# The gate of the embeddings of the last two blocks: eight block products against seven

## The chip, the cores and the metric

The kernel runs on 1 core of one Trainium2 chip. The metric is the device time of one execution in microseconds (us), as the median of several runs. A profile of one execution shows what each engine did: TensorE (PE) with its weight loads (PEld), VectorE (DVE), ScalarE (ACT), GpSimd (POOL), and the issue of transfers by SyncE (SP).

## The reference, cut to what matters

The kernel computes one layer of a streaming encoder for 2048 frames and 32 more, in blocks of 416 columns. The part that the change touches is the last line of `finish_layer`:

```python
def finish_layer(h, att, cv, p, w_out, g_ffn, w_gate_up, w_down, g_ple, w_ple_gate, w_ple_proj):
    h = h + jnp.concatenate([att, cv], axis=-1) @ w_out
    u = rms_norm(h, g_ffn)
    gate, up = jnp.split(u @ w_gate_up, 2, axis=-1)
    h = h + (jax.nn.silu(gate) * up) @ w_down
    g = jax.nn.sigmoid(rms_norm(h, g_ple) @ w_ple_gate)
    return h + g * (p @ w_ple_proj)
```

h has 1024 channels (8 tiles of 128), `w_ple_gate` is 1024 x 1024, p has 256 channels (2 tiles). Every product is made in float32 out of three passes: each operand is split into a high part (rounded to fp32r) and a low part (what is left), and high x high, high x low and low x high are summed. So one 128 x 128 weight tile against one 128 x 416 tile costs three matmuls.

## The kernel before, in words

Work is done block by block by `finish`; the last two blocks (A and B in what follows) are done together by `last_pair`, which shares every weight piece between them. `pair_pieces` (L1584) writes the order of the work out by hand as a list of units; unit n uses weight piece n, a 128 x 512 tile (12 matmuls) or 128 x 256 (6 matmuls). The up and gate products of the feed-forward part already use seven block products instead of eight (P1 to P7, after Strassen and Winograd): the two halves of the input channels and the two blocks form a 2 x 2 matrix, pairs of weight tiles another, and four of the seven products (P6, P3, P7, P5; `SUMMED`) use sums of weight tiles that POOL has made earlier and stored in `w_gu_sums`. The units at the end are

- `A m 4` and `A m 5` for m = 0 to 7: the rest of the down product of block A (12 and 6 matmuls), with `P7`, `P4` of the last hidden tile mixed into the first of them. The order is P3 (last), P7, A 0 4, P4, A 1 4, A 2 4, A 0 5, A 1 5, A 2 5, A 3 4, A 3 5, A 4 4, and so on;
- `B m 4` and `B m 5`: the same for block B;
- for each block e and each m: `G` twice (one half of the input channels each, 12 matmuls) and `E` (the projection of p, 6 matmuls): L1606 to L1609. This is 2 x 8 x 24 = 384 matmuls of gate and 96 of projection.

Every engine runs the same list in order, and an instruction that waits holds all behind it on its engine:

- SP, at its iteration n, issues `low_load(n + 4)` (L1887; it waits until PE has done unit n, for the low part's tile is one of four) and `raw_load(n + 6)` (L1871; it waits until ACT has cast piece n + 3, and for a summed piece until DVE has made its low part, since there are three raw tiles). Low parts of plain weights lie ready in DRAM; low parts of summed ones are made by DVE (`low`, L2180). All of this goes through SP's one queue.
- ACT, at iteration n, casts piece n + 3 to its high part (`piece_high`, L1642) and then does the unit's own work: squares for the norm after `A m 5` and `B m 5` (`square`, L1951, which waits for DVE's eviction), the high part of a normed tile (`high`, L1961) at the places `pa_at` (L2621), the square root (`root`, L1957), the sigmoid of a gate.
- DVE, at iteration n, first does what unit n - 1 left (`after`, L2129: the sum of squares, the low part of a normed tile), then `low(n + 2)`, then the scaling of a normed tile (`scaled`, L2089), then the eviction of unit n (L2276 for A and B; L2285 and L2288 for a gate times a projection, plus h).
- PE starts a unit when its high part is cast and its low part is there, and waits for a free PSUM bank. After unit `B 0 5` it does the matmul with ones that sums block A's squares (`norm`, L2300), for which DVE must have added the squares of all eight tiles of A.

The embeddings p of the two blocks are loaded at `A 3 4` and `B 0 4` and split by ACT (`p_high`, L1965) and DVE (`p_low`, L2174). The output of a unit E is stored by SP at the next unit (`y_store`, L1901).

## Time and profile before

| what | value |
|---|---|
| time, median of 3 runs | 2628.63 us (2628.45 to 2631.33) |
| time of the profiled execution | 2627.26 us |
| its span, first to last instruction | 2625.5 us |
| granted TensorE clock, mean | 0.999 |
| busy: PE, DVE, ACT, POOL | 99%, 69%, 47%, 18% |
| bytes moved | 675.05 MB, 257 GB/s over the span |
| last pair's A and B units and gates | about 2471 to 2621 us of the span |

The profile has a timeline by engine (start, duration, engine, line, operation, tiles, count, and in brackets the idle time before it and what ended it), groups of instructions by line and shape (busy time, mean ns of one, idle time before), stretches of time with the busy time of each engine, and the transfers with the median time from issue to landing. A row "x12" merges twelve instructions. A row "SPq" is the issue of a transfer, not the transfer.

### The profile page before, as it was taken

The page shows a single profiled execution, that of the slowest core. Times are in us where ns is not written, and L with a number is a line of the kernel's source. Part 1 is how long each engine was busy: PE and PEld are TensorE (multiplying, and loading weights), DVE is VectorE, ACT ScalarE, POOL GpSimd, SP SyncE. Part 2 cuts the span into 40 slices and gives each one's busy share as a digit, 9 for nine tenths or more (in the row PEclk, how much of TensorE's full clock was granted, in tenths as well). Part 3 has the DMA queues.
Part 4 walks back from the last instruction along what each step waited for, and adds up shares of the span by engine and source line. Part 5 has one row for each costly group of instructions (what it writes and reads, how often), then busy time and mean ns, then how long its engine had stood idle before and what let it go on. Part 6 is the DMA issues. An engine that isn't in the chain of part 4 may idle for free.

```text
span 2625.5 us, 40468 instructions
## 1 busy us (share of the span) xinstructions
PE 2603.7 (99%) x14408; PEld 2543.1 (97%) x14408; DVE 1808.7 (69%) x3307; ACT 1224.8 (47%) x2244; POOL 467.4 (18%) x513
## 2 busy tenths in 40 slices
PE   9999999999999999999999999999999999999999
PEld 8999999999999999999999999999999999999999
DVE  4555568988978888777766877788438655665452
ACT  5444367777764323443334443333436443443453
POOL 6222200000001333222332333332200000000000
PEclk9999999999999999999999999999999999999999
DMA  5667798888667898898898898888885555555677
GB/s 202 213 215 237 245 358 260 273 275 262 220 222 244 293 304 284 290 344 287 309 322 303 292 323 308 310 320 315 294 326 173 168 164 158 172 163 168 193 241 237
DMA packets 316115, 675.05 MB, mean 257 GB/s; under 512 B 36588, under 2 KB 172652, under 8 KB 315372
## 3 DMA queue, kind: packets, MB, share of 16 engines
q1 hardware_dynamic: 297676, 609.55, 70.0%
q0 software_dynamic: 18240, 62.93, 6.7%
q8 instruction: 116, 1.90, 0.3%
q14 instruction: 83, 0.68, 0.1%
HBM read 514.28 MB, written 160.10 MB: 257 GB/s over the span
## 4 chain that ended last, share of the span: by engine, by line
PE 83%; DVE 8%; DMA 4%; ACT 2%; issue 2%; SPq 0%; POOL 0%; DVEq 0%; ACTq 0%; POOLq 0%
PE psum L198 51%; PE psum L2313 22%; PE psum L1509 3%; PE psum L1485 2%; DVE y L2906 2%; PE psum L1473 1%; PE psum L1472 1%; DMA x<-in_w_gu 1%; DVE wres L2859 1%; ACT wres L2736 1%; DMA a_cr<-in_cache 1%; DMA x<-in_w_down 1%; DVE ul L685 0%; POOL wres L628 0%; DVE wres L2100 0%
## 5 line engine op out<-in xcount | busy, mean ns | idle before, releaser
L198 PE MATMUL psum<-uh,wres 128*128 128x416 f32 x3936 | 1118.7, 356 | 6.4 <-DVE wres L2859 2.7
L198 PEld LDWEIGHTS psum<-uh,wres 128*128 128x128 f32 x3936 | 737.2, 188 | 19.6 <-DVE wres L2859 4.9
L198 PE MATMUL psum<-ul,wres 128*128 128x416 f32 x1968 | 688.1, 350 | 0.0
L2736 ACT ACTIVATE wres<-x 128x1024 fp32r<-128x1024 f32 (+2 forms) x234 | 268.6, 1148 | 646.9 <-PE psum L198 561.2
L198 PE MATMUL psum<-wres 128*128 128x416 f32 x2304 | 447.8, 352 | 2.8 <-DVE wres L2859 2.8
L198 PEld LDWEIGHTS psum<-wres 128*128 128x128 f32 x2304 | 430.3, 188 | 10.2 <-DVE wres L2859 3.8
L2313 PE MATMUL psum<-wres 128*128 128x416 f32 x2056 | 418.6, 352 | 3.1 <-issue 0.9
L2313 PEld LDWEIGHTS psum<-wres 128*128 128x128 f32 x2056 | 383.3, 188 | 12.2 <-issue 6.6
L198 PEld LDWEIGHTS psum<-ul,wres 128*128 128x128 f32 x1968 | 370.4, 188 | 6.6 <-issue 1.4
L2906 DVE SCALAR_TENSOR_TENSOR y<-c_top,vec,y 128x416 f32<-128x416 f32 (+1 forms) x600 | 338.2, 630 | 0.8
L1651 ACT ACTIVATE wres<-c_top 128x512 fp32r<-128x512 f32 (+1 forms) x306 | 184.0, 603 | 191.7 <-PE psum L2313 54.0
L1687 POOL DMA_DIRECT2D c_top<-in_w_gu x88 | 62.5, 715 | 753.9 <-PE psum L198 504.7
L2313 PE MATMUL psum<-uh,wres 128*128 128x416 f32 x480 | 137.9, 353 | 0.3 <-issue 0.2
L2313 PE MATMUL psum<-c_hx,wres 128*128 128x416 f32 x640 | 137.2, 351 | 0.1
L1368 ACT ACTIVATE wres<-psum 128x384 fp32r<-128x384 f32 (+5 forms) x256 | 91.1, 405 | 90.7 <-PE psum L1485 90.2
L2859 DVE TENSOR_TENSOR wres<-x,wres 128x1024 fp32r<-128x1024 f32 (+2 forms) x74 | 105.0, 1419 | 26.5 <-ACT wres L2736 26.5
L1239 DVE TENSOR_TENSOR wres<-psum,wres 128x384 fp32r<-128x384 f32 (+5 forms) x256 | 111.0, 441 | 16.9 <-ACT wres L1368 16.6
L2313 PEld LDWEIGHTS psum<-c_hx,wres 128*128 128x128 f32 x640 | 119.6, 188 | 1.8 <-ACT wres L1651 0.5
L1689 POOL TENSOR_TENSOR c_top<-c_top 128x256 f32<-128x256 f32 x60 | 49.0, 817 | 334.3 <-DMA c_top<-in_w_gu 255.9
L1358 ACT ACTIVATE b_pr<-b_pr,b_nmx 128x640 f32<-128x640 f32 (+5 forms) x136 | 103.5, 761 | 4.1 <-DVE b_nmx L1218 4.1
L1509 PE MATMUL psum<-wres 128*128 128x256 f32 (+1 forms) x672 | 99.1, 280 | 0.0
L2313 PEld LDWEIGHTS psum<-uh,wres 128*128 128x128 f32 x480 | 89.7, 188 | 1.6 <-ACT wres L1651 0.6
(280 smaller groups left out, 3455.7 us busy)
## 6 DMA issues: line engine op xcount, KB each, us to landing
x<-in_w_gu SPq DMA_DIRECT2D x132, 512.0 KB, 5.1
wres<-w_gu_lo SPq DMA_DIRECT2D x88, 512.0 KB, 6.1
x<-in_w_down SPq DMA_DIRECT2D x48, 704.0 KB, 6.0
w_gu_sums<-c_top POOLq DMA_DIRECT2D x60, 512.0 KB, 6.4
c_top<-w_gu_sums SPq DMA_DIRECT2D x120, 256.0 KB, 3.0
w_gu_lo<-wres SPq DMA_DIRECT2D x44, 512.0 KB, 6.2
c_top<-in_w_gu POOLq DMA_DIRECT2D x88, 256.0 KB, 6.0
wres<-w_down_lo SPq DMA_DIRECT2D x32, 704.0 KB, 7.5
```

The source lines that it names most:

```text
L198: mm = nc.tensor.matmul(out, w[wp](kw), u[up](ku), start=first and n == 0 and j == 0, stop=last and n == len(kts) - 1 and j == 2)
L1239: last = nc.vector.tensor_tensor(dst(ptl), src, dst(pth).bitcast(F32), ALU.subtract)
L1358: nc.scalar.activation(pr[0:mq, q, 0:w], pr[0:mq, q, 0:w], ACT.Exp, scale=-1.0, bias=nmx[0:mq, q:q + 1], accum_out=rsum[0:mq, q:q + 1]).th ...
L1368: last = nc.scalar.activation(dst(pth), src, ACT.Copy)
L1485: mm = nc.tensor.transpose(ps_t[0:wd, part, at * P:at * P + mq], pr[0:mq, i % 3, k * P:k * P + wd], c["ident"][0:mq, 0:mq])
L1509: mm = nc.tensor.matmul(ps_o[:, q, q0:q0 + nq], rows, pt[0:wd, q, a, q0:q0 + nq], start=x == 0 and j == 0, stop=x == count - 1 and j == 1)
L1651: nc.scalar.activation(f["hi"][n % 4][:, cols], f["raw"][q][:, cols], ACT.Copy).then_inc(c["hi_done"], 1)
L1687: nc.gpsimd.dma_start(v[:, 2 * x:2 * x + 2, :], src).then_inc(moved, 16)
L2313: mm = nc.tensor.matmul(out, w[wp](k), r[rp], start=first and k == 0 and wp == rp == 0, stop=last and k == len(rights) - 1 and wp == 1, sk ...
L2736: nc.scalar.activation(whi[v % 2][:, 0:kts, :], raw[v % 2][:, 0:kts, :], ACT.Copy).then_inc(hi_done, 1)
L2859: nc.vector.tensor_tensor(wlo[v % 4][:, 0:kts, :], raw[v % 2][:, 0:kts, :], whi[v % 2][:, 0:kts, :].bitcast(F32), ALU.subtract).then_inc(l ...
L2906: last = nc.vector.scalar_tensor_tensor(y[:, ct, to], gw[:, ct, fro], vec[:, w:w + 1], y[:, ct, to], ALU.mult, ALU.add)
```

## The change

The gates of the two blocks become seven block products per pair of output tiles (`Q`, 4 pairs x 7 x 12 = 336 matmuls) in place of eight. The units E of block A move between the B units, those of block B and the Q units follow the hand-written order `CLOSING` (x = 0 to 35 is the place in it; `q0` is its first unit). The weight sums for Q are made within the last pair: SP loads four times 1 MB of gate weights at the units A 0 4, P4, A 1 4 and A 2 4 (`q_load`: the second to the fifth unit after the last P3), DVE makes four sums of 128 x 512 from each at A 4 4, A 5 4, A 6 4 and A 7 4 (`q_make`), SP stores each set of 1 MB at A 5 4, A 6 4, A 7 4 and B 0 4 (`q_store`), where it waits for DVE's sums. P3, P5, P6 and P7 of Q then use these sums as pieces, whose low parts DVE makes. The sums of normed tiles (`last_sums`) follow the pattern of the feed-forward part; block differences `dr`, which POOL made there, are made by DVE here. Outputs of P1, P6, P5 and of E are copied out of PSUM by ACT; P2, P7 and P4 are added to them by DVE; after the sigmoid, `finished` multiplies by the projection and adds h. The load of block B's p moves to A 6 5, and ACT's wait for POOL's last weight sum moves from the start of the last pair to its unit 28. The diff, cut to its core:

```diff
+CLOSING = ("P1 0", "P1 1", "E 0", "E 1", "P1 2", "E 2", "E 3", "P1 3", "E 4", "E 5", "P2 0", "E 6", "E 7", "P2 1", "P2 2", "P2 3",
+           "P6 0", "P6 1", "P6 2", "P6 3", "P5 0", "P7 0", "P5 1", "P4 0", "P7 1", "P3 0", "P4 1", "P3 1", "P5 2", "P7 2", "P5 3",
+           "P4 2", "P7 3", "P3 2", "P4 3", "P3 3")
...
+    def gate(d, p):
+        return {"op": "Q", "m": p, "d": d, "kts": KH, "summed": d in SUMMED}
+
+    def projection(e, m):
+        return {"op": "E", "e": e, "m": m, "kts": KP, "summed": False}
...
-    us += [down("B", m, n) for m in range(KD) for n in (4, 5)]
-    for e in range(2):
-        for m in range(KD):
-            us += [{"op": "G", "e": e, "m": m, "h": h, "kts": KH, "summed": False} for h in range(2)]
-            us.append({"op": "E", "e": e, "m": m, "kts": KP, "summed": False})
+    for m in range(KD):
+        us += [down("B", m, 4), down("B", m, 5), projection(0, m)]
+    us += [projection(1, int(e[2:])) if e[0] == "E" else gate(e[:2], int(e[3:])) for e in CLOSING]
...
+    if op == "Q":
+        d, p = u["d"], u["m"]
+        if u["summed"]:
+            r = 4 * (KF + 2 * CHUNKS + p) + SUMMED[d]
+            return s["w_s"][r * P:(r + 1) * P, :]
+        r, h = 2 * p + (d == "P4"), int(d != "P1")
+        return w["w_ple"][r * P:(r + 1) * P, h * KH * P:(h + 1) * KH * P]
...
+    q_load = {at["P3", KF - 1] + 2 + p: p for p in K4}
+    q_make = {at["A", 4 + p, 4]: p for p in K4}
+    q_store = {at["A", 5 + p, 4] if p < 3 else at["B", 0, 4]: p for p in K4}
...
+            if u["summed"] and u["op"] == "Q":
+                sp.wait_ge(x_in[4 + u["m"]], 16 * (SINGLE + 4))
...
+        def sums_load(p):
+            sp.wait_ge(used, U + at["P3", KF - 1] + 1)
+            rows = t["w_ple"][2 * p * P:2 * (p + 1) * P, 0:2 * KH * P].rearrange("(x p) n -> p x n", x=2)
+            sp.dma_start(q_sums[p].rearrange("p (x h) n -> p x (h n)", x=2), rows).then_inc(x_in[p], 16)
+
+        def sums_store(p):
+            sp.wait_ge(u_raw, raw_at["qs", p, 3])
+            r = 4 * (KF + 2 * CHUNKS + p)
+            sp.dma_start(s["w_s"][r * P:(r + 4) * P, :].rearrange("(e p) n -> p e n", e=4), q_sums[p]).then_inc(x_in[4 + p], 16)
...
-            if n == at["B", 0, 4]:
+            if n in q_load:
+                sums_load(q_load[n])
+            if n in q_store:
+                sums_store(q_store[n])
+            if n == at["A", 6, 5]:
                 sp.wait_ge(p_lo, SINGLE + 1)
                 p_load(1)
-            if n and us[n - 1]["op"] == "E":
-                y_store(n - 1)
-        y_store(NP - 1)
+            if n - 2 in first_done:
+                y_store("P2", first_done[n - 2])
+            if n >= 2 and us[n - 2]["op"] == "Q" and us[n - 2]["d"] in ("P7", "P4", "P3"):
+                y_store(us[n - 2]["d"], us[n - 2]["m"])
...
-        act.wait_ge(f["sums_moved"], sums_stored(SUMS - 1))
...
+            if i == 12:
+                act.wait_ge(f["sums_moved"], sums_stored(SUMS - 1))
...
                 square(m, 1 + (op == "B"), sb if op == "B" else sa, op)
+                if op == "B" and m >= KH:
+                    nc.scalar.activation(b22r[m - KH], hb[:, m, :], ACT.Identity,
+                                         scale=vec[:, V_GPLE + m:V_GPLE + m + 1]).then_inc(u_hi, 1)
...
-                high("pa", k, "pa", uh[:, k, :], par[k])
...
+                high("pa", k, "pa", uh[:, k, :], uar[k])
+            if op == "E" and (u["e"], m) == (0, 0):
                 p_high(1)
...
+            if x == 2:
+                root(3, 5, sb)
+            if x == 9:
+                for k in K4:
+                    high("qt2", k, "qt2", t2h[k], t2r[k])
...
+            if op == "E":
                 act.wait_ge(used, U + n + 1)
...
+                copy(proj[u["e"] * KD + m], bank(6 * u["e"] + m % 2), e_out)
+            if op == "Q" and u["d"] in ("P1", "P6", "P5"):
+                act.wait_ge(used, U + n + 1)
...
+                copy(q_tile[u["d"]][m], bank(m), kept)
+            if op == "Q" and u["d"] in ("P2", "P7", "P4"):
+                act.wait_ge(left, L0 + left_at["q", u["d"], m])
+                nc.scalar.activation(q_tile[u["d"]][m], q_tile[u["d"]][m], ACT.Sigmoid).then_inc(sig_out, 1)
...
+            if op == "Q" and u["d"] == "P3":
+                act.wait_ge(used, U + n + 1)
+                for cols in HALVES if n == NP - 1 else [slice(0, N)]:
+                    nc.scalar.activation(q12[m][:, cols], bank(m)[:, cols], ACT.Sigmoid).then_inc(sig_out, 1)
...
+                if op == "B" and m >= KH:
+                    k = m - KH
+                    dve.wait_ge(u_hi, T0 + hi_at["qgb22", k])
+                    nc.vector.scalar_tensor_tensor(t3r[k], hb[:, k, :], vec[:, V_GPLE + k:V_GPLE + k + 1], b22r[k],
+                                                   ALU.mult, ALU.subtract).then_inc(u_raw, 1)
+            if n in first_done:
+                finished("P2", first_done[n])
+            if op == "Q" and u["d"] in ("P7", "P4", "P3"):
+                finished(u["d"], m)
...
+
+
+            e, m = output(d, p)
+            o, v, h = done_at[d, p] - 1, q_tile[d][p], hb if e else ha
+            for i, cols in enumerate(HALVES if o == 2 * KD - 1 else [slice(0, N)]):
+                dve.wait_ge(sig_out, S0 + sig_at["q", d, p, i])
+                dve.wait_ge(e_out, YB + e * KD + m + 1)
+                nc.vector.tensor_tensor(v[:, cols], v[:, cols], proj[e * KD + m][:, cols], ALU.mult).then_inc(gs_out, 1)
+                dve.wait_ge(gs_out, G0 + KF + o + 1 + i)
+                nc.vector.tensor_tensor(v[:, cols], v[:, cols], h[:, m, cols], ALU.add).then_inc(y_out, 1)
...
+            if x == 2:
+                for k in K4:
+                    nc.vector.tensor_tensor(dr[k], uar[KH + k], uar[k], ALU.subtract).then_inc(made, 1)
+                inverse(3, sb)
+            if x == 3:
+                dve.wait_ge(n_r, NN + 4)
+                for p in K4:
+                    dve.wait_ge(x_in[4 + p], 16 * (SINGLE + 4))
+                for k in K4:
+                    times(t3r[k], ("qgap", k))
+                    less(t2r[k], uar[k], t3r[k], ("qt3", k))
+            if x == 4:
+                for k in K4:
+                    scaled(b12r[k], hb, k, V_GPLE, sb, 3)
+            if x == 5:
+                for k in K4:
+                    u_low("qt2", k, t2l[k], t2r[k], t2h[k])
+            if x == 6:
+                for k in K4:
+                    less(t1r[k], b12r[k], uar[k], ("qub", k))
...
+            for e, name, low, src, hi in ((15, "qt1", t1l, t1r, t1h), (17, "qt3", t3l, t3r, t3h), (19, "qt4", t4l, t4r, t4h),
+                                          (22, "qb22", b22l, b22r, b22h)):
+                if x == e:
+                    for k in K4:
+                        u_low(name, k, low[k], src[k], hi[k])
...
+        def weight_sums_of(p):
+            a11, a12, a21, a22 = (q_sums[p][:, e, :] for e in range(4))
+            dve.wait_ge(x_in[p], 16 * (SINGLE + 4))
+            for i, (dst, a, b, op) in enumerate(((a22, a21, a22, ALU.add), (a21, a21, a11, ALU.subtract),
+                                                 (a11, a22, a11, ALU.subtract), (a12, a12, a11, ALU.subtract))):
+                if i:
+                    dve.wait_ge(u_raw, raw_at["qs", p, i - 1])
+                nc.vector.tensor_tensor(dst, a, b, op).then_inc(u_raw, 1)
...
+            if n in q_make:
+                weight_sums_of(q_make[n])
             second_sums(i)
+            last_sums(n - q0)
...
+            if op == "Q" and u["d"] in ("P2", "P7", "P4"):
+                d = u["d"]
+                dve.wait_ge(kept, KEPT + kept_at["q", {"P2": "P1", "P7": "P5", "P4": "P6"}[d], m])
                 dve.wait_ge(used, U + n + 1)
...
+                nc.vector.tensor_tensor(q_tile[d][m], q_tile[d][m], bank(4 + m % 2), ALU.add).then_inc(left, 1)
...
+            elif op == "Q":
+                d = u["d"]
...
+                elif d == "P2":
+                    if m == 1:
+                        pe.wait_ge(n_sd, NN + 4)
+                    else:
+                        evicted(*(("B", 4), None, ("q", "P2", 0), ("q", "P2", 1))[m])
+                elif d == "P7":
+                    evicted("q", *(("P2", m + 2) if m < 2 else ("P4", m - 2)))
+                elif d == "P4":
+                    evicted("q", "P7", m)
+                else:
+                    pe.wait_ge(kept, KEPT + kept_at["q", {"P6": "P1", "P5": "P6", "P3": "P5"}[d], m])
+                ready = {"P1": lows("pa"), "P2": lambda k: lows("pa")(k + KH), "P6": lows("qt2"), "P5": lows("qt1"), "P7": lows("qt3"),
+                         "P4": lows("qt4"), "P3": lows("qb22")}[d]
+                mm = product(bank(4 + m % 2 if d in ("P2", "P7", "P4") else m), w, RIGHT[d], d in ("P1", "P2", "P7"), True,
+                             None if m else ready, d not in ("P1", "P2", "P7"))
...
-            if op == "G" and (u["e"], m, u["h"]) == (0, 0, 1):
-                pe.wait_ge(n_sd, NN + 3)
-                norm(3, 3, 3, sb)
+            if n == q0 + 1:
+                norm(3, 5, 3, sb)
...
-            "pa_at": {down_b + r: k for k, r in enumerate((4, 5, 7, 8, 10, 11, 13, 14))},
+            "pa_at": {down_b + r: k for k, r in enumerate((6, 8, 9, 11, 12, 14, 15, 17))},
```

## Rows read from the trace of the kernel before

**Rows 1.** The page's busy times, with share of the span and instruction counts.
```profile
PE 2603.7 (99%) x14408; PEld 2543.1 (97%) x14408; DVE 1808.7 (69%) x3307; ACT 1224.8 (47%) x2244; POOL 467.4 (18%) x513
```

**Rows 2.** The chain that ended last, in order of time: start, duration, what.
```profile
2535.23 86.15 PE psum L2313 x456
...
2622.50 0.37 DVE c_top L2288
```

**Rows 3.** The timeline of PE, from the A units to the gates.
```profile
2482.87 1.29 PE L2313 MATMUL psum<-wres 128*128 128x416 f32 x6
...
2503.27 0.86 PE L2302 MATMUL psum<-y,ones 128*128 128x416 f32 x2
2503.65 1.62 PE L2313 MATMUL psum<-wres 128*128 128x416 f32 x6
...
2529.63 0.43 PE L2313 MATMUL psum<-uh,wres 128*128 128x416 f32 x1 [0.19 <-issue]
...
2540.74 1.29 PE L2313 MATMUL psum<-wres 128*128 128x416 f32 x6
...
2546.40 1.29 PE L2313 MATMUL psum<-wres 128*128 128x416 f32 x6
```

**Rows 4.** Transfers: SP's timeline; landing of single issues; a stretch (last columns share, GB/s).
```profile
2479.66 0.33 SPq L1892 DMA_DIRECT2D wres<-w_down_lo  x1
...
wres<-w_down_lo SPq DMA_DIRECT2D x1, 256.0 KB, 2.9
...
wres<-w_down_lo SPq DMA_DIRECT2D x1, 128.0 KB, 3.4
...
c_top<-in_p SPq DMA_DIRECT2D x1, 416.0 KB, 4.6
wres<-w_down_lo SPq DMA_DIRECT2D x1, 128.0 KB, 4.5
...
1895.00:1900.00 5.00, 5.00 (x29) 4.95 (x28) 3.77 (x7) 2.30 (x4) 1.07 (x2) 1.00 1.03 418
```

**Rows 5.** The timeline of DVE at the A units.
```profile
2486.47 0.59 DVE L2276 TENSOR_TENSOR z<-psum,z 128x416 f32<-128x416 f32 x1 [1.02 <-PE psum L2313]
2487.68 0.59 DVE L2083 TENSOR_TENSOR y<-y 128x416 f32<-128x416 f32 x1 [0.62 <-ACT y L1955]
...
2492.76 1.02 DVE L2177 TENSOR_TENSOR wres<-c_top,wres 128x832 fp32r<-128x832 f32 x1 [1.09 <-ACT wres L1949]
```

**Rows 6.** Groups by shape, 2440 to 2626 us: busy, mean ns, idle before.
```profile
L1651 ACT ACTIVATE wres<-c_top 128x512 fp32r<-128x512 f32 x60 | 37.4, 627 | 47.4 <-DMA c_top<-in_w_ple 36.3 <-DMA c_top<-in_w_down 7.5 <-PE psum L2313 1.9
...
L2087 DVE RECIPROCAL y<-y 128x416 f32<-128x416 f32 x2 | 5.5, 2752 | 3.8 <-ACT y L1959 3.8
L2091 DVE SCALAR_TENSOR_TENSOR plain<-z,vec,y 128x416 f32<-128x416 f32 x8 | 5.2, 645 | 0.0
...
L2100 DVE TENSOR_TENSOR ul<-plain,uh 128x416 fp32r<-128x416 f32 x8 | 4.7, 588 | 2.5 <-ACT uh L1949 2.5
L2185 DVE TENSOR_TENSOR wres<-c_top,wres 128x512 fp32r<-128x512 f32 x7 | 4.7, 683 | 0.0
...
L1955 ACT ACTIVATE y<-x 128x416 f32<-128x416 f32 x8 | 4.4, 552 | 9.8 <-DVE x L2276 9.8
L1949 ACT ACTIVATE uh<-plain 128x416 fp32r<-128x416 f32 x8 | 4.4, 544 | 3.6 <-DVE plain L2091 3.6
```

**Rows 7.** The timeline of DVE: two neighbours that don't depend on each other, two that do.
```profile
2527.31 0.58 DVE L2100 TENSOR_TENSOR ul<-plain,uh 128x416 fp32r<-128x416 f32 x1
2527.81 0.64 DVE L2091 SCALAR_TENSOR_TENSOR plain<-z,vec,y 128x416 f32<-128x416 f32 x1
...
2536.50 0.59 DVE L2285 TENSOR_TENSOR c_top<-psum,c_top 128x416 f32<-128x416 f32 x1 [2.35 <-ACT c_top L2075]
2537.13 0.59 DVE L2288 TENSOR_TENSOR c_top<-c_top,z 128x416 f32<-128x416 f32 x1
```

**Rows 8.** The timeline of ACT: the first sigmoid of the gates.
```profile
2534.58 1.28 ACT L2075 ACT_TABLE_LOAD   x1
2535.88 0.52 ACT L2075 ACTIVATE c_top<-psum 128x416 f32<-128x416 f32 x1
```

**Rows 9.** Landing of the gate's weight pieces, 2534 to 2616 us.
```profile
c_top<-in_w_ple SPq DMA_DIRECT2D x28, 256.0 KB, 3.9
```

More of the change, by code:

```diff
@@ L1939, in _ @@
         for m in range(KD):
-            sp.wait_ge(x_in[m], 16 * (SINGLE + 3))
+            sp.wait_ge(x_in[m], 16 * (SINGLE + 4))
         for q in range(4):
@@ L1966, in p_high @@
             act.wait_ge(p_in, 16 * (SINGLE + e + 1))
-            if e:
-                act.wait_ge(p_lo, SINGLE + 1)
-            first = 9 * KH * P + (24 + 4 * e) * N
-            copy(flat[:, first:first + KP * N], p_raw, p_hi)
+            act.wait_ge(used, U + (at["A", KD - 1, 5] if e else at["P7", KF - 1]) + 1)
+            copy(p_tiles[e][0], p_raw, p_hi)
         def hidden_high(blk, j):
@@ L2069, in _ @@
+            if x == 21:
+                for k in K4:
+                    high("qb22", k, "qub4", b22h[k], b22r[k])
+            if op == "E":
                 act.wait_ge(used, U + n + 1)
-                if u["e"] or m >= 2:
-                    act.wait_ge(y_out, unit(u["e"], m) - 1)
-                else:
+                copy(proj[u["e"] * KD + m], bank(6 * u["e"] + m % 2), e_out)
+            if op == "Q" and u["d"] in ("P1", "P6", "P5"):
+                act.wait_ge(used, U + n + 1)
+                if (u["d"], m) == ("P1", 0):
@@ L2416, in _ @@
             else:
                 e = u["e"]
-                if e == 0 and m < 4:
-                    evicted("B", m + 4)
+                if m < 2:
+                    evicted(*(("B", m + 6) if e else ("gb", KF - 2 + m)))
                 else:
-                    pe.wait_ge(e_out, unit(e, m) - 3)
+                    pe.wait_ge(e_out, YB + e * KD + m - 1)
                 if m == 0:
                     pe.wait_ge(p_lo, SINGLE + e + 1)
-                mm = product(bank(4 + m % 4), w, [(ph[e][k], pl[e][k]) for k in range(KP)], True, True)
+                mm = product(bank(6 * e + m % 2), w, PH[e], True, True)
```

165 lines of the change are left out of this document (94 added, 71 removed).

## The prediction, made before the result was known

> **What bounds the kernel now.** I read the page first: PE is busy 99% of the span, DVE 69%, ACT 47% [rows 1]. Then the chain of waits: from 2535.23 us on it is PE alone, 86.15 us long, to the last gates, and then 1.5 us of DVE [rows 2]. So matmuls taken away shorten the end one for one, as long as nothing else becomes late. The timeline of PE gives the pace: 30 matmuls from 2540.74 to 2546.40 [rows 3], so 0.189 us each, 2.27 us for a unit of 12, 1.13 for one of 6. It also shows the one weak stretch: the B units run from 2503.65 to 2529.63 [rows 3], 26.0 us, where their 126 matmuls need 23.8. About 2.1 us are lost there to ACT and DVE handing tiles to each other. The timelines of DVE and SP and the groups by shape give the price of all that the change puts on these engines.
>
> **Removed.** 384 gate matmuls become 336: 48 x 0.189 = **9.1 us** less. That this many go is plain from the unit list, so that the change does not do what it says is no case here.
>
> **Four loads of 1 MB at the A units.** The low part of A 3 4 is issued at 2479.66 and lands in 2.9 us, at 2482.56; PE starts that unit at 2482.87 [rows 3, 4]. 0.3 us are to spare. The new loads are issued after A 0 4 (54 matmuls before 2482.87, so from about 2473.7), P4, A 1 4 and A 2 4. Three are ahead of this low part in SP's queue. What waiting behind a big load costs is in the trace: behind the 416 KB of p a 128 KB piece lands in 4.5 us, else in 3.4 [rows 4], so 0.43 MB hold it 1.1 us, 390 GB/s; the fastest 5 us of the trace moved 418 [rows 4]. At 400, the three loads (3.15 MB), five ordinary pieces (0.66) and the part itself (0.26) take 10.2 us and end at 2483.9; with 2.0 us of landing it is there at 2485.9, 3.0 late. The next one, of A 3 5, stands behind the fourth load (1.44 MB, 3.6 us): 1.4 more. After that the queue is ahead again. I take **+4.4 us**. Below it is 0, if small transfers get past the big ones, above it 5.5 at the 350 GB/s or so that a stretch of small packets may leave. The Trainium skill (DMA: Bandwidth & Descriptors, Specifications) puts what HBM gives one core at about 358 GB/s; by that the term would be 6.0 as an estimate. The row of 418 GB/s speaks against it.
>
> **Sixteen sums on DVE at A 4 to A 7.** A 128x512 item is 0.683 us [rows 6]; each waits for the one before, and such a pair starts 0.63 apart where one takes 0.59 [rows 7], so 0.71 each, 2.85 per set. Before, DVE's round per m is eviction 0.59, ACT's square 0.55 [rows 6], addition 0.59: 1.8 us of the 3.4 that PE takes [rows 5]. With a set behind the addition it is 4.6. Counting from the end of A 3, the evictions of A 4 to A 7 start at 4.8, 10.3 (the low part of p, 1.02 [rows 5], falls between), 14.9 and 19.4 us, the last instead of 13.8. The sum of squares is ready at 21.2. PE wants it after B 0 5, at 17.0 ([rows 3]: the matmul with ones at 2503.27). PE stands for **+4.2 us**; 2.5 if the sums start as close as independent ones do (0.5 apart for 0.59 [rows 7]), 5.5 if ACT's casts get between its squares. Queued behind: ACT's squares and casts, SP's stores (two wait 2 to 3 us for DVE, with low_load and raw_load behind them), all inside this wait. The four stores (1 MB, 2.6 us each) go by while PE stands; without that cover they would hold low parts for up to 3 us more.
>
> **The B units.** Three units per m now, 4.53 us of PE. Tiles of block A are scaled at B m 4 and at E, never at B m 5, so each needs its own round: scaled 0.65, ACT's high part 0.54, low part 0.51 (start to start) [rows 6, 7], twice, and eviction, square, addition once: 5.2 us per m with the gaps of 0.03, 5.8 at m = 4 and 5, where ACT's new copy of h and DVE's new difference follow the square. Before, two of these steps shared a round in some m. From the reciprocal (2.75 [rows 6]) on, the casts for B 4 4 to B 7 4 come 0.3 to 1.2 us after PE wants them: 3.3 us lost in place of 2.1. **+1.3 us**; from -2.1, if the longer m covers all of it, to +3.
>
> **The closing.** From P6 0 on DVE has, start to start: 14 low parts of summed pieces at 0.6 (0.683 less the 0.08 by which independent items overlap), 24 items for the sums of tiles at 0.51, 9 additions at 0.51, 16 finished tiles at 1.13 (0.62 + 0.51), and eight waits of about 0.6 for a sigmoid whose sum it has just made: 48 us [rows 6, 7] beside 20 units or 45.3 us of PE. So DVE is the bound in the second half: P4 1, P3 1, P5 2, P7 2 and P5 3 each wait 0.1 to 0.65 us for a low part or for an eviction, and the sigmoid's table load (1.28 [rows 8]) before the first sigmoid makes a cast 0.6 us late at P2 2. I count 2.9 us on PE, and behind PE's last matmul 2.1 us of DVE for 1.5 now: **+3.5 us**; 0 if DVE keeps ahead, 9 by the rival below. The Trainium skill (ScalarE: Activation LUTs, What ACT_TABLE_LOAD costs) counts about 2.66 us for a switch, with a drain; by that 1.4 us more as an estimate. In the rows the sigmoid starts 1.30 us after the load does, so I stay with that.
>
> **At nothing.** ACT's later wait for POOL's last sum: that was long made. ACT's copies of E (0.52, as the sigmoid out of PSUM [rows 8]), with four casts fewer: ACT is half idle. E's weight pieces move with E: a B round then loads 1 MB in 4.53 us, as many GB/s as 0.75 MB in 3.4 now; if they came late, E would wait 1 us or so. `dr` on DVE (4 x 0.51): ahead of the reciprocal, while DVE waits for the root; 2 us if that cover goes. The earlier load of p: 1.1 us of a queue that PE's stand covers. The second root needs no table load, as no sigmoid comes between.
>
> **Sum.** -9.1 + 4.4 + 4.2 + 1.3 + 3.5 = +4.3 us, against the profiled execution (2627.26, span 2625.5) 2631.6. The runs' median is 1.4 us above that execution; the prediction is for the median: **2632.9 us**, own range 2629 to 2637. 0.2% (5.3 us) is about what a measurement of this kernel can tell from no change, so bounds are 2623.4 and 2633.9.
>
> **Rivals.**
> S, slower: the weights' own loop sets the pace of the closing. raw_load(n + 6) waits for DVE's low part of piece n + 3, so one turn is issue 0.4, landing 3.9 [rows 9], cast 0.63 [rows 6], about 0.9 behind another item of ACT, 1.7 behind one or two finished tiles of DVE, low part 0.68: 8.2 us for three units, 6.8 of PE. From P6 1 to the end six turns lose 1.4 each, 8.4 in place of 2.9: +9.8, **2638.4**. For it: DVE is full there. Against: fewer transfers in this stretch, so landing may take 3 us; it decides once landing passes 2.5.
> N, no hold: small pieces pass the loads. -9.1 + 0 + 4.2 + 1.3 + 3.5 = -0.1, **2628.5**. Against it is the 1.1 us behind p.
> F, faster: the saved matmuls come through. No hold, B's longer m recovers the 2.1, DVE keeps ahead in the closing; only the norm's wait stays: -9.1 + 4.2 - 2.1 = -7.0, **2621.6**. For it: DVE and ACT are at half load in the gates now; against: the chains counted above.
>
> **Chances.** Forecast 0.38, S 0.30, N 0.14, F 0.18. Of the forecast's own range a third lies above 2633.9; N is within, F faster but for 0.04, S slower but for 0.02: faster 0.14, same 0.45, slower 0.41. The range leaves out about 0.1 at either end: 2622 to 2640.
>
> **What would show it.** Matmul count 48 lower. PE idle before A 3 4 and A 3 5 of some 4 us, ended by a transfer of w_down_lo (rivals N, F: none). PE idle before the matmul with ones of block A, 4 us, ended by DVE's addition, with 128x512 items before it. In the B units PE waits for ACT's casts, near 3 us. In the closing PE waits for DVE's low parts and additions, and DVE is busy over 90% (S: the waits run back to a raw landing). The prediction is wrong if the low part of A 3 4 lands on time behind the loads, or if DVE is idle half of the closing.

## The result, and the profile after

The changed kernel takes **2633.19 us** (median of 9 runs, 2630.94 to 2636.0); the kernel before, in runs taken in turn with these, 2625.82. The ratio is **1.0033, 95% interval 1.0024 to 1.0042**: 8.7 us slower, clear of the 0.2% (7.4 us by the two medians). The profiled execution took 2635.49 us, span 2633.8. The predicted 2632.9 lies 0.3 us from the measured time, and that is luck: it was 4.3 us above the kernel before, about half of what the change cost, and the kernel before ran 2.8 us shorter here than in the runs forecast from. Two terms were too small, and this document is mostly about them.

The busy times [rows 1] show what left: 48 matmuls, 14408 to 14360.

```profile
PE 2599.3 (99%) x14360; PEld 2534.0 (96%) x14360; DVE 1841.5 (70%) x3387; ACT 1238.1 (47%) x2282; POOL 463.5 (18%) x513
```

The timeline of PE (start, duration, line and operation, in brackets the idle time before and what ended it) answers to [rows 3]. A stand is time in which PE is idle. The rows have the second half of A 0 4; A 2 5, A 3 4, then the rest of A 3 4 and A 3 5, then A 4 4; A 7 5, B 0 5, block A's norm, E 0 0, B 1 4; B 6 4, B 7 4 and P1 0, late for their casts; the first and the last of four short stands of the closing. The two rows behind them are those of before for the second half of A 0 4 and for A 4 4.

```profile
2470.66 1.29 PE L2461 MATMUL psum<-c_hx,wres 128*128 128x416 f32 x6
...
2482.54 1.37 PE L2461 MATMUL psum<-c_hx,wres 128*128 128x416 f32 x6 [1.52 <-DMA wres<-w_down_lo]
2486.09 2.42 PE L2461 MATMUL psum<-wres 128*128 128x416 f32 x6 [2.18 <-issue]
2488.31 3.75 PE L2461 MATMUL psum<-c_hx,wres 128*128 128x416 f32 x12
2491.90 1.30 PE L2461 MATMUL psum<-wres 128*128 128x416 f32 x6
...
2505.40 1.37 PE L2461 MATMUL psum<-c_hx,wres 128*128 128x416 f32 x6 [0.88 <-DMA wres<-w_down_lo]
2510.69 1.37 PE L2461 MATMUL psum<-c_hx,wres 128*128 128x416 f32 x6 [1.65 <-issue]
2512.95 0.94 PE L2450 MATMUL psum<-y,ones 128*128 128x416 f32 x2 [0.89 <-DVE y L2174]
2513.40 1.62 PE L2461 MATMUL psum<-wres 128*128 128x416 f32 x6
2516.41 1.37 PE L2461 MATMUL psum<-wres 128*128 128x416 f32 x6 [1.40 <-issue]
...
2541.92 1.41 PE L2461 MATMUL psum<-wres 128*128 128x416 f32 x6 [0.95 <-ACT wres L1665]
2547.77 1.41 PE L2461 MATMUL psum<-wres 128*128 128x416 f32 x6 [1.03 <-ACT wres L1665]
2553.15 0.43 PE L2461 MATMUL psum<-uh,wres 128*128 128x416 f32 x1 [0.56 <-ACT wres L1665]
...
2608.98 2.50 PE L2461 MATMUL psum<-wres 128*128 128x416 f32 x12 [0.34 <-issue]
...
2624.47 4.77 PE L2461 MATMUL psum<-wres 128*128 128x416 f32 x24 [0.38 <-issue]
```

```profile
2471.54 1.29 PE L2313 MATMUL psum<-c_hx,wres 128*128 128x416 f32 x6
...
2486.27 1.29 PE L2313 MATMUL psum<-wres 128*128 128x416 f32 x6
```

Cut into three stretches, with what the matmuls need at 0.189 us taken off, PE loses (us):

| stretch | before | after |
|---|---|---|
| second half of A 0 4 to block A's norm (nominal 31.7) | 0.0 | 10.6 |
| norm to the first gate product (nominal 24.2; after, with E, 33.3) | 2.2 | 6.9 |
| gates, after with E 1, to PE's last matmul (nominal 91.1; 73.0) | 0.6 | 3.1 |

With -9.1 for the matmuls and 0.4 for a longer tail behind PE (1.9 us for 1.5 [rows 2]) that is +9.1 us from A 0 4 to the end. The stages ahead, which no edit touched, put A 0 4 0.9 us earlier in this execution; the spans differ by 8.3.

The first stretch again, by landing times of single issues (four loads were issued; here the first, then the fourth with the low parts of A 3 4 and A 3 5; KB, us), by the issue of A 3 5's low part, and by stretches (busy us of PE, PEld, DVE, ACT, POOL, then granted clock, DMA share, GB/s):

```profile
plain<-in_w_ple SPq DMA_DIRECT2D x1, 1024.0 KB, 5.2
...
plain<-in_w_ple SPq DMA_DIRECT2D x1, 1024.0 KB, 9.7
wres<-w_down_lo SPq DMA_DIRECT2D x1, 256.0 KB, 7.2
...
wres<-w_down_lo SPq DMA_DIRECT2D x1, 128.0 KB, 9.6
```

```profile
2480.16 0.48 SPq L1942 DMA_DIRECT2D wres<-w_down_lo  x1
```

```profile
2480.00:2488.00 8.00, 4.30 (x18) 3.57 (x17) 2.29 (x5) 2.57 (x6) 0.00 (x0) 0.77 1.03 401
2486.00:2489.00 3.00, 2.91 (x8) 2.81 (x9) 0.59 (x1) 1.07 (x2) 0.00 (x0) 0.50 1.03 392
2512.00:2520.00 8.00, 5.72 (x27) 4.72 (x26) 2.12 (x3) 4.82 (x9) 0.00 (x0) 1.00 1.06 402
```

A low part of 256 KB that landed in 2.9 us [rows 4] takes 7.2, one of 128 KB 9.6, at 401 GB/s: the hold behind the loads is there, at the rate forecast. But behind PE's stands of 1.5 and 2.2 us the granted clock was 0.50, the lower of its two levels (1.2 GHz), and six matmuls took 2.42 us in place of 1.29. Not all of that came on top: the low part of A 3 5 landed at 2489.7 (issued at 2480.16, 9.6 us), and at the full clock PE would have been done with A 3 4 at 2488.4 and have stood for it. The last row is the stretch around block A's norm, E 0 0 and B 1 4: the stores fill the queues there, at 402 GB/s.

### The profile page after: what moved, and what is told of

Read it like the earlier page. It is cut to its first block, busy times and chain, and to the rows that moved or that the text cites. A ratio compares the mean times of both kernels' runs of the same rounds, so it can differ in the third digit from the quotient of the medians.

```text
span 2633.8 us, 40510 instructions
## 1 busy us (share of the span) xinstructions
PE 2599.3 (99%) x14360; PEld 2534.0 (96%) x14360; DVE 1841.5 (70%) x3387; ACT 1238.1 (47%) x2282; POOL 463.5 (18%) x513
## 4 chain that ended last, share of the span: by engine, by line
PE 82%; DVE 7%; DMA 6%; ACT 2%; issue 2%; SPq 1%; POOL 0%; DVEq 0%; ACTq 0%; POOLq 0%
PE psum L198 51%; PE psum L2461 21%; PE psum L1509 3%; DMA x<-in_w_gu 3%; PE psum L1485 2%; PE psum L1473 1%; PE psum L1472 1%; DVE wres L3018 1%; DVE y L3065 1%; ACT wres L2895 1%; DMA a_cr<-in_cache 1%; DMA x<-in_w_down 1%; DVE ul L685 0%; DMA c_top<-in_w_ple 0%; POOL wres L628 0%
## 5 line engine op out<-in xcount | busy, mean ns | idle before, releaser
L198 PE MATMUL psum<-uh,wres 128*128 128x416 f32 x3936 | 1118.8, 355 | 6.6 <-DVE wres L3018 3.3
L198 PEld LDWEIGHTS psum<-uh,wres 128*128 128x128 f32 x3936 | 736.6, 188 | 20.9 <-DVE wres L3018 6.2
L198 PE MATMUL psum<-wres 128*128 128x416 f32 x2304 | 447.6, 352 | 3.1 <-DVE wres L3018 3.0
L2461 PE MATMUL psum<-wres 128*128 128x416 f32 x2104 | 430.9, 353 | 11.1 <-issue 7.2
L198 PEld LDWEIGHTS psum<-wres 128*128 128x128 f32 x2304 | 430.3, 188 | 10.5 <-DVE wres L3018 4.0
L2461 PEld LDWEIGHTS psum<-wres 128*128 128x128 f32 x2104 | 392.3, 188 | 23.6 <-issue 14.5
L3065 DVE SCALAR_TENSOR_TENSOR y<-c_top,vec,y 128x416 f32<-128x416 f32 (+1 forms) x600 | 328.8, 616 | 0.8
L2461 PE MATMUL psum<-uh,wres 128*128 128x416 f32 x416 | 120.1, 353 | 0.6 <-ACT wres L1665 0.6
L2292 DVE TENSOR_TENSOR wres<-c_top,wres 128x512 fp32r<-128x512 f32 x136 | 92.9, 684 | 2.2 <-ACT wres L1665 2.2
```

The lines of the kernel that those rows point to most:

```text
L198: mm = nc.tensor.matmul(out, w[wp](kw), u[up](ku), start=first and n == 0 and j == 0, stop=last and n == len(kts) - 1 and j == 2)
L2292: nc.vector.tensor_tensor(f["lo"][slot(n)], f["raw"][(n + 2) % 3], raw(f["hi"][n % 4]), ALU.subtract).then_inc(lo_done, 1)
L2461: mm = nc.tensor.matmul(out, w[wp](k), r[rp], start=first and k == 0 and wp == rp == 0, stop=last and k == len(rights) - 1 and wp == 1, sk ...
L3065: last = nc.vector.scalar_tensor_tensor(y[:, ct, to], gw[:, ct, fro], vec[:, w:w + 1], y[:, ct, to], ALU.mult, ALU.add)
```

## The experiments

Ratios below are to the kernel before, run in turn with each kernel; 0.0010 is 2.6 us. Differences to the changed kernel are between medians of runs taken at different times. The stages ahead of A 0 4 vary from execution to execution (it starts at 2463.9 us in the trace of small_sums, at 2478.0 in that of no_stores, whose profiled execution took 2641.58), so the text compares stretches of the traces and not their ends.

### One cost taken out at a time, then all

**no_loads**: the sums' loads go, GpSimd fills their room.

```diff
-            if n in q_load:
-                sums_load(q_load[n])
+        pool.wait_ge(used, U + at["P3", KF - 1] + 1)
+        for p in K4:
+            nc.gpsimd.memset(q_sums[p], 0.0).then_inc(x_in[p], 16)
```

> The four 1 MB loads of the weights for the sums are left out (GpSimd sets their room to zero instead, so the sums are zero and half of the block products use none of the weights); DVE's sums and the four stores stay. Theory (the loads hold the low parts in SP's queue, and TensorE's clock falls behind the stand): from the first item of A 2 5 to the first of A 4 4 it takes 4.5 to 5 us instead of 11.0, the granted clock stays at 1.00 there, and the time is 6 to 7 us below the changed kernel, about 2626.7. Rival (the low parts are late because the A units ask for more than the queues move, with the loads or without): the stands of 1.5 and 2.2 us stay, the time is within 1.5 us of the changed kernel's 2633.2.

Measured: 2628.36 us, ratio 1.0014 (1.0003 to 1.0025), 4.8 us below the changed kernel. From the second half of A 0 4 to A 4 4 it takes 14.7 us, as before, with no stand and the clock at 1.00: that term is the loads'. A part came back behind it. PE reached the norm with the stores still in SP's queue, and B 1 4 then stood 2.05 us:

```profile
2499.83 1.37 PE L2457 MATMUL psum<-c_hx,wres 128*128 128x416 f32 x6 [1.64 <-issue]
2502.25 0.94 PE L2446 MATMUL psum<-y,ones 128*128 128x416 f32 x2 [1.05 <-DVE y L2167]
...
2506.38 1.38 PE L2457 MATMUL psum<-wres 128*128 128x416 f32 x6 [2.05 <-issue]
2507.59 3.99 PE L2457 MATMUL psum<-c_hx,wres 128*128 128x416 f32 x12
```

**small_sums**: DVE's sums are made over 8 columns instead of 512.

```diff
-            a11, a12, a21, a22 = (q_sums[p][:, e, :] for e in range(4))
+            a11, a12, a21, a22 = (q_sums[p][:, e, 0:8] for e in range(4))
```

> The sixteen sums of DVE are made over 8 of their 512 columns each (the rest of the sums is what was loaded, so the outputs are not those of the reference); loads and stores stay whole. Theory (each set of sums stands ahead of an eviction of block A and so delays its norm): from A 4 4 to E 0 0 it takes 17.4 to 18 us instead of 21.5, and the time falls by 3.5 to 4.5 us, to about 2629. Rival (the norm is late because the stores hold the low parts of A 7 and B 0 in SP's queue, and DVE's sums lie beside that): 20 us or more stay, and the time falls by under 1.5 us.

Measured: 2634.11 us, ratio 1.0035 (1.0022 to 1.0049). No gain, and 21.8 us from A 4 4 to E 0 0, as the rival said. DVE's evictions now wait for PE, and PE waits for low parts held by the stores; the landing of two stores and three low parts (issues from 2497 to 2508 us) shows who holds them:

```profile
2498.91 1.38 PE L2461 MATMUL psum<-wres 128*128 128x416 f32 x6 [0.80 <-issue]
...
2502.44 1.37 PE L2461 MATMUL psum<-c_hx,wres 128*128 128x416 f32 x6 [1.02 <-DMA wres<-w_down_lo]
...
2513.05 1.42 PE L2461 MATMUL psum<-wres 128*128 128x416 f32 x6 [2.15 <-issue]
```

```profile
w_gu_sums<-plain SPq DMA_DIRECT2D x2, 1024.0 KB, 7.0
...
wres<-w_down_lo SPq DMA_DIRECT2D x3, 128.0 KB, 6.7
```

**no_stores**: the stores go, the summed pieces are read from sums of other weights.

```diff
-            if n in q_store:
-                sums_store(q_store[n])
...
-            r = 4 * (KF + 2 * CHUNKS + p) + SUMMED[d]
+            r = 4 * p + SUMMED[d]
```

> The four 1 MB stores of the sums are left out with SP's waits for them, and the block products read sums of other weights that lie in memory, of the same size; loads and sums stay. Theory (the stores hold the weights of A 7 to B 2 in SP's queue, about 3 us of stands in the B units behind the norm): from E 0 0 to the first item of the closing it takes 36 to 37 us instead of 39.75, the stand of 0.9 us before A 7 5 goes, and the time falls by 3 to 4 us, to about 2629.7. Rival (as forecast: the stores run beside the stand for the norm and cost nothing; the B units lose only by the rounds of DVE and ScalarE): 39 us or more stay, the time is within 1 us of the changed kernel's.

Measured: 2634.28 us, ratio 1.0032 (1.0018 to 1.0047). No gain either: the norm to P1 0 takes 39.3 us for 40.2, some 2 us of it lost to the lower clock. The low parts come in time; now PE stands 3.50 us in one piece for DVE's sum of squares, and then runs at the lower clock (the stretch, with columns as above):

```profile
2520.45 1.72 PE L2439 MATMUL psum<-y,ones 128*128 128x416 f32 x2 [3.50 <-DVE y L2165]
2521.35 4.59 PE L2450 MATMUL psum<-wres 128*128 128x416 f32 x12
```

```profile
2520.00:2524.00 4.00, 3.54 (x8) 2.77 (x9) 1.83 (x3) 2.15 (x5) 0.00 (x0) 0.50 0.44 131
```

So DVE's sums and the stores are two covers of one loss. Whichever is taken away, the other still makes PE late at the norm: from A 4 4 to it 20.0 us in small_sums and 21.1 in no_stores, for 21.1 in the changed kernel and 17.0 before.

**no_cost**: the three edits together.

> Loads, stores and all but 8 columns of each of DVE's sums are left out together; what stays is the closing by seven block products with its new order of the units. Theory (the three costs add up and nothing else was lost before the closing): 6.5 + 4.1 + 3 = 13 to 14 us less than the changed kernel, about 2619.5, which is some 6 us faster than the kernel before: the 9.1 us of the left-out matmuls less about 3 us that DVE's items cost in the closing. Rival (the costs overlap, one stand takes the place of another, or the B units and the closing keep their losses whatever comes before): 2623 or more.

Measured: **2621.61 us, ratio 0.9988** (0.9979 to 0.9998): 11.6 us below the changed kernel, and 3.0 below the one before. With the loads gone already, sums and stores together are worth 6.8 us (2628.36 to 2621.61); each alone, with the loads in place, gave nothing. Each alone without the loads was not run. From A 0 4 to the norm PE loses 0.3 us. What stays is 4.6 us in the B units and 3.0 in the closing:

```profile
2534.04 1.42 PE L2446 MATMUL psum<-wres 128*128 128x416 f32 x6 [1.04 <-ACT wres L1665]
...
2539.64 0.43 PE L2446 MATMUL psum<-uh,wres 128*128 128x416 f32 x1 [0.77 <-ACT wres L1665]
...
2595.49 2.51 PE L2446 MATMUL psum<-wres 128*128 128x416 f32 x12 [0.35 <-issue]
```

### What is left: the B units and the closing

**none_spread**: no_cost, with block A's tiles one per round.

```diff
-            "pa_at": {down_b + r: k for k, r in enumerate((6, 8, 9, 11, 12, 14, 15, 17))},
+            "pa_at": {down_b + r: k for k, r in enumerate((5, 8, 11, 14, 17, 20, 23, 24))},
```

> The kernel without loads, sums and stores (same parts left out as there), with the eight block A items of the norm one per round of the B units. Theory (DVE's and ScalarE's chain sets the B units): from E 0 0 to the closing's first product it takes 33.5 to 35 us instead of 37.5, the time falls from 2621.6 to 2618 to 2619.5. Rival (the weights' loop of load, cast and low part sets them): 37 us or more stay, no change of the time.

Measured: 2620.74 us, ratio 0.9981 (0.9973 to 0.9989). In place the theory holds: from E 0 0 to P1 0 34.8 us for 37.5, and no cast is late between B 4 4 and P1 0. 0.9 us comes back in the closing (76.9 for 76.0), where the last two tiles now hold ACT's copies of E ahead of P1 1. The medians show 0.9 us, less than the two traces' 1.8 and not clear of nothing.

**none_gpsimd**: no_cost, with GpSimd in DVE's place for the last multiplication and addition of each output.

```diff
-            if n in first_done:
-                finished("P2", first_done[n])
...
+        for n, u in enumerate(us):
+            if n in first_done:
+                finished("P2", first_done[n])
...
```

> The kernel without loads, sums and stores (same parts left out as there), with the 16 multiplications and additions that finish the outputs made by GpSimd instead of DVE: some 19 us of DVE's 48 in the closing go to an idle engine. Theory (DVE's items set the loss of the closing): the closing takes 73 to 74 us instead of 76.0, less 1 to 2 us that GpSimd's slower last items add to the tail (its 128x256 items took 0.82 to 0.98 us before): 2619.5 to 2621.5. Rival (the weights' loop of load, cast and low part sets the closing, as the forecast's slower rival said): TensorE's stands of 0.2 to 0.4 us stay, closing 75.5 or more, and the time rises by the longer tail to 2622 to 2624.

Measured: 2627.66 us, ratio 1.0013 (1.0003 to 1.0024). Slower in all, but it answers the question. With DVE relieved, PE runs 216 matmuls of the closing without a stand (40.96 us, 216 x 0.189 = 40.8) and the closing takes 74.6 us for 76.0. Three of its four stands are gone: DVE's items set those. (The weights' own loop has a step of DVE in it, so this run alone does not part the two; the part on the closing below does.) The fourth, before P4 3, stayed and grew to 0.84. What was gained is lost behind PE: GpSimd's items take 1.1 to 1.5 us, it falls behind, and its last one ends 10 us after PE.

```profile
2566.50 40.96 PE L2448 MATMUL psum<-wres 128*128 128x416 f32 x216
2608.30 4.03 PE L2448 MATMUL psum<-wres 128*128 128x416 f32 x20 [0.84 <-issue]
```

```profile
2622.47 0.62 POOL L2425 TENSOR_TENSOR y<-y,x 128x208 f32<-128x208 f32 x1
```

### The whole change, with its sums placed otherwise

**hidden_sums**: 16 loads and 16 stores of 256 KB, one for nearly each unit.

```diff
+    l0, s0 = at["P6", KF - 1], at["A", 3, 5]
+    for e, n in enumerate((0, 1, 2, 2, 3, 4, 5, 5, 6, 7, 8, 9, 10, 12, 13, 15)):
+        q_load.setdefault(l0 + n, []).append((Q_ORDER[e // 4], e % 4))
...
+    q_make = dict(zip((at["A", 1, 4], at["A", 2, 4], at["A", 3, 4], at["A", 5, 4]), Q_ORDER))
```

> Loads, sums and stores are all made in full, but as 16 loads and 16 stores of 256 KB, one for nearly each unit: the loads from P6 21 on (as the rooms come free) to A 4 4, DVE's sets at A 1 4, A 2 4, A 3 4 and A 5 4, the stores from A 3 5 to B 2 5. Theory (the loss is that of 1 MB transfers asked faster than the queues' 400 GB/s and of sums in the four rounds ahead of the norm; spread out they fit beside the weights' own 230 GB/s): nearly all of the 11.8 us between the changed kernel and the one without loads, sums and stores comes back, 2621.5 to 2625 us, no stand of TensorE over 1 us between A 0 4 and B 1 4, granted clock 1.00 there. Rival (the bytes themselves are what costs, 8 MB in SP's queue at 400 GB/s, however they are cut): 2628 or more.

Measured: 2628.91 us, ratio 1.0019 (1.0010 to 1.0028): below the changed kernel, but in the rival's range. The theory had counted bytes against 400 GB/s; in this stage the DMA engines reach a share of 1 at 344 to 374; that the pieces of 128 KB among them are the reason is not shown. PE loses 5.7 us from A 0 4 to the norm, and DVE stands 4.12 us for the last load.

```profile
2466.00:2474.00 8.00, 8.00 (x44) 7.88 (x43) 4.35 (x8) 2.46 (x5) 0.00 (x0) 1.00 1.04 374
2474.00:2482.00 8.00, 7.87 (x43) 7.46 (x41) 6.64 (x11) 3.17 (x7) 0.00 (x0) 1.00 1.01 344
```

**hidden_spread**: the same with block A's tiles one per round (the edit of none_spread).

> The kernel with the sums spread out, and the eight block A items of the norm (two per round of B 2 to B 5) spread one per round from E 0 1 to the first product of the closing. Theory (two items per round make DVE's and ScalarE's chain 5.2 to 5.85 us against TensorE's 4.53): 2 to 3.5 us below the kernel with the sums spread out alone, 2618 to 2622, and so 3 to 6 us faster than the kernel before. Rival (the weights' own loop of load, cast and low part sets B): no difference to it.

Measured: 2631.59 us, ratio 1.0025 (1.0013 to 1.0036). A miss: no gain, where none_spread had one. The stores run through these rounds here, and B 4 4 alone stands 1.96 us, for a low part that was issued behind the last store and took 4.3 us.

**sums_at_gate**: all sets beside the gate and up products of j 17 to 21, where the DMA share is 0.5.

```diff
+    q_sums = [top[:, 4 * N + 4 * q * KH * P:4 * N + 4 * (q + 1) * KH * P].rearrange("p (e n) -> p e n", e=4) for q in (0, 1, 0, 1)]
...
+    q_make = {at[e]: p for p, e in enumerate((("P1", 18), ("P5", 18), ("P5", 19), ("P5", 20)))}
```

> Loads, sums and stores are all made in full, as 16 loads and 16 stores of 256 KB, but some 60 us earlier, beside the gate and up products of j 17 to 21, in the room of the hidden tiles of j 19 to 21, which aren't written yet; DVE's sets stand where it waits 2.7 and 2.1 us for TensorE. Theory (bytes and DVE's time cost nothing where the queues stand at a DMA share of 0.5 and DVE at half of its time): the A and B units run as in the kernel without loads, sums and stores, granted clock 1.00, no stand of TensorE over 0.3 us in the gate products; 2621 to 2623.5 us, 1 to 4 us faster than the kernel before. Rival (256 KB in SP's queue hold the gate products' weights as the 1 MB ones hold those of A, or DVE's sets delay the evictions there): 2626 or more.

Measured: 2635.89 us, ratio 1.0038 (1.0023 to 1.0053). A miss: the A units are free of loss (31.7 us to the norm), but the gate products lose more. The third set's loads share three units with the second's stores and land late. DVE, in order, stands 2.94 us for them (and 5.10 for the fourth set's); ACT then stands 4.07 for DVE's next tile, its casts of weights are late, and PE stands four times for about 2 us, with the lower clock behind each:

```profile
2432.74 2.87 DVE L2385 TENSOR_TENSOR c_top<-c_top 128x512 f32<-128x512 f32 x4 [2.94 <-DMA c_top<-in_w_ple]
```

```profile
2436.77 0.55 ACT L2025 ACTIVATE c_hx<-c_top 128x416 fp32r<-128x416 f32 x1 [4.07 <-DVE c_top L2429]
```

```profile
2438.65 6.31 PE L2471 MATMUL psum<-wres 128*128 128x416 f32 x24 [2.10 <-ACT wres L1665]
...
2449.62 6.33 PE L2471 MATMUL psum<-wres 128*128 128x416 f32 x24 [2.15 <-DVE wres L2302]
```

**sums_at_gate_spread** and **sums_at_gate_help** build on it: the tiles of block A at (5, 8, 11, 14, 15, 17, 20, 21), then four subtractions and four outputs on GpSimd.

> The kernel with the sums at the gate products, and the eight block A items of the norm one per round of the B units from E 0 1 on, two in round 5 only, the last at B 7 4 (the spread before ended in the closing and gave 0.9 us of its 2.7 back there). Theory (DVE's and ScalarE's chain of two items per round sets the B units): from E 0 0 to the closing's first product 34.5 to 35.5 us instead of 37.5, the time 2 to 3 us below the kernel with the sums at the gate products alone, 2618.5 to 2621. Rival (as with the sums spread out over A and B, where spreading the items gained nothing): no difference.

> The kernel before this one, and GpSimd makes four subtractions of the closing (the differences for the fourth block product) and the multiplication and addition of the four outputs that are ready first: 12 of DVE's items, 7 us of its 48. Theory (DVE sets the closing, which takes 76.0 us against 72.9 of matmuls; GpSimd's items take 1.1 to 1.5 us but none of these is last): closing 74.5 to 75.3 us, the time another 0.7 to 1.5 us lower, 2617.5 to 2620. Rival (GpSimd's items slow DVE's beside them, as its 128x512 items went from 0.69 to 1.39 us in the kernel where GpSimd finished all outputs): no gain or up to 1 us more.

Measured: 2634.6 us, ratio 1.0045 (1.0031 to 1.0060), and 2637.62, ratio 1.0044 (1.0029 to 1.0060). Both keep the loss at the gate products. Of their own questions the traces tell: the norm to P1 0 takes 37.1 and 36.6 us for 38.1, so the spread gives 1.0 to 1.4 us, less than its theory; the closing with GpSimd's help takes 78.6 us for 76.2, and DVE's items beside GpSimd's take up to 2.5 times as long (1.47 us for 0.58; four low parts 4.76 us, with 2.1 us usual). The help's rival was right.

```profile
2581.15 4.76 DVE L2205 TENSOR_TENSOR wres<-plain,wres 128x416 fp32r<-128x416 f32 x4
```

**sums_in_halves**: two sets beside the gate products of j 17 to 19, two at the A units, no two pieces in one unit, no wait of DVE, and block A's tiles as in the run before.

```diff
+    g, l0, b0 = at["P1", 17], at["P6", KF - 1], at["B", 0, 4]
+    loads = [(g + i, l0 + j) for i, j in zip(range(8), (0, 1, 2, 3, 4, 5, 6, 8))]
+    stores = [(g + i, j) for i, j in zip((10, 11, 12, 13, 16, 17, 18, 19), (l0 + 12, l0 + 16, l0 + 20, b0 + 1, b0 + 4, b0 + 7, b0 + 10, b0 + 13))]
...
+    q_make = {at["P1", 18]: 0, at["P1", 19]: 1, at["A", 1, 4]: 2, at["A", 3, 4]: 3}
```

> Loads, sums and stores in full, cut to 256 KB and thinned out: of two sets the loads, sums and stores lie beside the gate and up products of j 17 to 19, with three units or more between the last load and DVE's set (in the run with all sets there DVE stood 2.9 us for a load, which held the hidden tile's low part, the casts and then TensorE); of the other two the loads run from P6 21 to A 1 4, the sets are made at A 1 4 and A 3 4, and the stores are one per round from A 2 5 to B 4 5. The norm's items are spread as in the run before. Theory (what costs is a queue or an engine that stands, not the bytes: with no more than one transfer of 256 KB per unit and no wait of DVE for one, the loads, sums and stores are free): no stand of TensorE over 0.5 us before B 1 4, granted clock 1.00, 2619.5 to 2623 us, 1.5 to 5 us faster than the kernel before. Rival (any 8 MB more in SP's queue in these stages cost some of TensorE's time): 2625 to 2630.

Measured: **2623.53 us, ratio 0.9999** (0.9990 to 1.0008). The place is right: no stand from the gate products to the norm (32.0 us from A 0 4 for 42.3 after the change), with the clock at 1.00 there. The time is some 9 us below the changed kernel, level with the one before, and 0.5 above what the theory gave.

```profile
2420.00:2430.00 10.00, 10.00 (x55) 9.91 (x54) 7.05 (x12) 5.38 (x10) 0.00 (x0) 1.00 0.84 270
...
2480.00:2490.00 10.00, 10.00 (x53) 9.51 (x52) 6.77 (x12) 4.80 (x10) 0.00 (x0) 1.00 0.94 306
```

It still loses 4.1 us in the B units (0.98 for a cast at B 3 4, 0.71 at B 4 4) and 3.8 in the closing. The theory holds up to the norm. Behind it the stretches are 0.2 and 0.5 us longer than in sums_at_gate_spread (37.3 us for 37.1, 76.8 for 76.2), which has the same tiles and no loads, sums or stores in them; so by the traces these cost about 1 us here. By the ratios the kernel is 2.9 us behind no_cost (0.9999 for 0.9988), but the intervals overlap. That it beats the kernel before isn't shown.

## Why the prediction was right, and where it was wrong

- **Removed, -9.1**: 48 matmuls less, at 0.189 us. Right.
- **Four loads, +4.4**: the mechanism was right, two sizes were not; it measured 6.5 (21.2 us from A 0 4 to A 4 4 for 14.7). The queues moved 401 GB/s as taken. The first size is the landing: by A 3 4 PE was 4.0 us late (1.7 lost before A 2 5, which the sum had on time, and 2.3 before A 3 4), for 3.0 forecast; what held the low parts 1.0 us longer stays open. The low part of A 3 5 came 1.4 us later still, as forecast. The second is the step from the lateness of a low part to time: it priced only the stand. Behind it the clock was granted at 0.50, and A 3 4 and A 3 5 took 5.8 us instead of 3.4; 1.4 of these 2.4 us PE would have stood for A 3 5 anyway, so 1.0 was new. The upper bound was also mis-added: by the term's own steps 350 GB/s makes 6.3, not 5.5. The Trainium skill (DMA: Bandwidth & Descriptors, Specifications), by whose 358 GB/s the term came to 6.0, is nearer in the sum, but not in the cause: the stretch moved 401. Rival N falls with no_loads.
- **Sixteen sums, +4.2**: the stretch from A 4 4 to E 0 0 measured +4.1 (21.5 us for 17.4), and DVE's set took 2.87 us where 2.85 was forecast. But in part that is luck: small_sums shows that the term is not DVE's alone. In the changed kernel the sign looked for, 4 us of idle time before the norm ended by DVE's addition, is 0.89 us; 0.88 before A 7 5 and 1.65 before B 0 5 ended with low parts issued behind the first and the second store. Only in no_stores is it one stand of 3.50. The sentence that the stores go by under PE's stand, with up to 3 us more "without that cover", was the right warning: without DVE's sums the stores still cost 3.0 us up to the norm.
- **The stores at nothing**: this step failed. The cover ends with the stand, and the queue did not. The third store was issued at 2508.73 and the fourth at 2513.31, behind the norm. B 1 4 stood 1.40 us for a low part issued behind the third, and the norm to P1 0 takes 40.2 us with the stores, 37.9 in no_cost: 2.3 us that no term held.
- **The B units, +1.3**: 4.6 us are lost in no_cost for 2.2 before, so +2.4. The step that failed is the sum over the late casts. They are late by 0.5 to 1.0 us at B 4 4, B 6 4, B 7 4 and P1 0, as forecast, but a low part is late too (0.29), and at each stand PE loses about 0.2 us more than the idle time in brackets, which the count left out. That DVE's and ACT's rounds are the cause, none_spread shows: 2.7 us go when each has one tile, and 1.9 stay, about what before lost.
- **The closing, +3.5**: 2.5 more lost on PE and 0.4 of tail, 0.6 under the forecast. The stands before P5 2, P7 2 and P5 3 end with a low part that DVE made right behind other items, as forecast; the fourth, before P4 3, with the landing of a low part from DRAM, which was not. DVE was busy 84% from 2590 to 2630 us, not over 90%; the rest is mostly its waits of 0.62 for a sigmoid. none_gpsimd shows DVE as the cause of three of the four, and rival S falls: no stand ran back to a landing of raw weights, for ACT had cast these three pieces 3.5 to 5.5 us before DVE came to their low parts, and S's 8.4 us did not come. The sigmoid's table load cost nothing here: it had ended 1.1 us before the sum that the sigmoid waits for.
- **The classes**: within 0.2% was given 0.45, slower 0.41. The own range reached past the bound, and the two sizes missed (the loads' low parts and the clock, 2.1 us; the stores and rounds in B, 3.4) lay on the slower side both. Rival F named a floor of -7.0 us; with all new costs out, no_cost is 3.0 us below the kernel before, as F's two gifts (B's longer rounds and a DVE that keeps ahead) don't come.

## What to carry to other kernels

A saving on the engine that sets the time is worth its full length only if the work that buys it finds free queues and free rounds: here 9.1 us cost 11.6 us of loads, sums and stores where they were put, and about 1 us by the traces (2.9 by the ratios, not clear of nothing) where each unit took at most 256 KB more and DVE waited for none of them. When two new costs end at the same wait, removing one proves nothing; take out both, then each. A median that comes out as forecast proves little when the kernel before has moved too. And a DVE that waits for a transfer holds everything behind it in its order, so a sum belongs well after its load, not next to it.
